# A hybrid Fourier and attention step: reciprocal on five columns, other chunks in one FFN, modulation loads on VectorE

## The chip, the cores and the metric

The kernel runs on one NeuronCore of a Trainium2 chip. The metric is device time in microseconds: the median over repeated executions, lower is better. Times inside the execution come from one profiled run.

## The reference

Two layers work on 640 tokens (512 latent, 128 prompt) of width 1024. Each is a half-step SwiGLU FFN, a token mixer (Fourier group beside multi-head latent attention) and a second half-step FFN; an RMSNorm closes the whole. Each part starts from a norm that is modulated by vectors of a conditioning input:

```
def _rmsnorm(x, g):
    y = x * rsqrt(mean(x * x, -1) + EPS);  return y * g
def _swiglu(h, wg, wu, wd):
    return (silu(h @ wg) * (h @ wu)) @ wd
mod = silu(c) @ w_mod[l] + b_mod[l]            # nine vectors of 1024 in a layer
sh1, sc1, g1, sh2, sc2, g2, sh3, sc3, g3 = split(mod, 9)
h = _rmsnorm(x, norm_ffn1) * (1 + sc1) + sh1
x = x + 0.5 * g1 * _swiglu(h, w_ffn1_gate, w_ffn1_up, w_ffn1_down)
... mixer with sh2, sc2, g2 ...
h = _rmsnorm(x, norm_ffn2) * (1 + sc3) + sh3
x = x + 0.5 * g3 * _swiglu(h, w_ffn2_gate, w_ffn2_up, w_ffn2_down)
```

D_FF is 2816, that is 22 blocks of 128 rows.

## The kernel before

Everything lies transposed: 128 features on the partitions, 640 tokens along the free axis. Each operand is split into a rounded part and a rest (hi on ScalarE, lo on VectorE, `lo_of`, L1610), and each product is three matmuls (`product`, L629). Five engine programs are written out by hand in one fixed order each, and wait for each other by semaphores.

There are four FFNs (`ffn_step`), called the first to the fourth here: step 0 and 1 in layer 0, 2 and 3 in layer 1, with a mixer between 0 and 1 and between 2 and 3. An FFN runs over 22 **pairs** (a block of gate and up weights). For a pair seven products P1 to P7 are made (a Strassen scheme of two by two), from whose sums VectorE forms gate and up (c11, c12, c21, c22). GpSimd adds the weights that the scheme needs (`weight_sums`, L589), ScalarE rounds them (`hi_a`, `hi_s`, `hi_34`, `hi_22`) and VectorE takes the rests (`lo_a`, `lo_s`, `lo_34`, `lo_22`).

The pairs come in four **chunks** of 6, 5, 6, 5 (`CHUNKS`, L61). After each chunk stands a **down phase**: eight output tiles, each with n pairs times six matmuls (`down_tiles`, L789); VectorE updates x with each tile (`update`), and splits the down weights three tiles ahead (`lo_down`). A tile may start in PSUM when the update three tiles before is done. After the update of the sixth tile VectorE does `lo_34` of the next chunk's first pair, which waits for ScalarE's `hi_34`, which waits for GpSimd's sums, which wait for the phase's last `lo_down`. In the last down phase of an FFN the next norm is prepared: scaled x, differences, squares. After the second FFN that is the long form, with `split_h` and `split_differences`.

**The norm.** h is used without its 1/rms; the gate and up sums are multiplied by it later. In the FFN's first pair TensorE adds the squares over the partitions by matmuls with ones (`norm_sum`, L654), ScalarE takes the root of all 640 columns (`rms`, L1172) and VectorE the reciprocal, 128x640 (`inverse`, L1709), in its order between `lo_s` of the next pair and `c21`. `up_scaled` and `gate_scaled` wait for it. The same three stand at the end of the kernel, followed by eight products that give y (L2137).

**Modulation.** A vector of 1024 is the sum of eight loads of w_mod, 128x1024 each, that come through two buffers `wm`; a load into a buffer is issued when the one two before it has been used. Each load is used either by TensorE (`mod_product`, four matmuls of a quarter of the array's columns) or by VectorE (`mod_part`, two instructions of 128x1024, one for each kind of token). Vectors of stage 0 are made during the pairs, all on TensorE. Those of stage 1, nine in all, are made in the down phases of the first three chunks of the first three FFNs: `TILE_ORDER` (L111) gives for each load its engine and its slot, the tile at which it is used. At the phase's end TensorE adds up what VectorE has gathered (`mod_sum`, L689), and waits for the last load before that.

Of the kernel before, what the change touches and what calls it, by code (L numbers as in the profile page):

```python
# [31 lines left out]
P = 128  # L32
# [28 lines left out]
CHUNKS = [6, 5, 6, 5]  # L61
FIRST = [0, 6, 11, 17, 22]
UNIT = KT // 2 * P
DOWN_MAX = CHUNKS[0] * P
# [38 lines left out]
def made(*vectors):  # L103
# [19 lines left out]
def load_order():  # L123

    loads = []
    for n, (_, c, stage, _, _) in enumerate(MADE):
        for k, by, slot in (TILE_ORDER[c] if stage else [(k, "PE", k // 2) for k in range(KT)]):
            loads.append((FIRST_MADE + n, k, by, slot))
    return loads
# [25 lines left out]
def chunk_of(t):  # L155

    c = max(n for n in range(4) if FIRST[n] <= t)
    return c, t == FIRST[c], t == FIRST[c + 1] - 1


def product_counts():

    counts, n = {}, 0
    for pair in range(FFNS * PAIRS):
        _, first, last = chunk_of(pair % PAIRS)
# [13 lines left out]
def up_bank(pair, name):  # L179

    f, t = divmod(pair, PAIRS)
    first = f * PAIRS + FIRST[chunk_of(t)[0]]
    return (DONE[pair, name] - DONE[first, "P1"]) % UP_BANKS
# [17 lines left out]
def tiles_before(pair):  # L201

    return (pair // PAIRS * 4 + chunk_of(pair % PAIRS)[0]) * KT
# [29 lines left out]
def build(nc, i, o):  # L233
    ctx = ExitStack()
    with ctx:  # L235
# [59 lines left out]
        with ExitStack() as ffn:  # L295
            t_hi, t_lo = sb("t_hi", [P, KT // 2, TW], F32R, ffn), sb("t_lo", [P, KT // 2, TW], F32R, ffn)
            a_hi, a_lo = sb("a_hi", [P, CHUNKS[0], T], F32R, ffn), sb("a_lo", [P, CHUNKS[0], T], F32R, ffn)
            wm = [sb(f"wm{n}", [P, D], F32, ffn) for n in range(2)]
# [69 lines left out]
        def root_of(nn):  # L368

            return std if nn % 3 == 1 else acc  # L370
# [32 lines left out]
        s_sum, s_std, s_rstd = sem("squares_summed"), sem("std_ready"), sem("rstd_ready")  # L403
        s_coef, s_half = sem("coefficients_ready"), sem("half_gates_ready")
# [38 lines left out]
        def _(sp):  # L443
# [45 lines left out]
            def down_load(f, c, j):  # L489
                last = f * PAIRS + FIRST[c + 1] - 1  # L490
# [6 lines left out]
                w, col = CHUNKS[c] * P, (c % 2) * CHUNKS[0] * P  # L497
                sp.dma_start(down_raw(j, w), i["w_down"][f // 2, f % 2, c // 2, ORDER[j], :, col:col + w]).then_inc(s_draw[j % 2], 16)

            def ffn_loads(f):  # L500
# [16 lines left out]
                for c in range(4):  # L517
                    for t in range(FIRST[c], FIRST[c + 1]):
                        if t + 2 < PAIRS or follows:
                            pair_load(g0 + t + 2)  # L520
                        if t == FIRST[c + 1] - 1:
                            for j in range(2):
                                down_load(f, c, j)
                        mod_loads(c, 0, t - FIRST[c])
# [42 lines left out]
        def _(pool):  # L567
# [21 lines left out]
            def weight_sums(pair):  # L589
# [9 lines left out]
                elif chunk_of(t)[1]:  # L599
# [24 lines left out]
        def _(pe):  # L624
# [35 lines left out]

            def arriving(nn, k):
# [52 lines left out]
            def up_product(g, name, cols, weights, xhi, xlo, before=None):  # L714

                b, n = up_bank(g, name), DONE[g, name]
                first = g - g % PAIRS + FIRST[chunk_of(g % PAIRS)[0]]
# [19 lines left out]
            def ffn_step(l, f, nn):  # L737
# [5 lines left out]
                def p1(g):  # L743
                    pe.wait_ge(s_loa, g + 1)
                    start = g == g0
                    c, first, _ = chunk_of(g - g0)
# [7 lines left out]
                def cycle(g, following, c, n):  # L754
# [15 lines left out]
                    if start:  # L770
                        norm_sum(nn)
# [4 lines left out]
                    if start:  # L776
                        pe.wait_ge(s_std, nn + 1)
# [6 lines left out]
                    pe.wait_ge(s_lo22, g + 1)  # L784
                    up_product(g, "P4", ext, unit(2), differences(t_hi, TB, TW), differences(t_lo, TB, TW))
                    if not start:
                        p3()

                def down_tiles(c):  # L789
                    n, d0, upd = CHUNKS[c], (step * 4 + c) * KT, xupd0 + c * KT  # L790
                    last = g0 + FIRST[c + 1] - 1
# [37 lines left out]
                for c in range(4):  # L829
                    tiles = range(FIRST[c], FIRST[c + 1])  # L830
# [266 lines left out]
            norm_sum(3 * DEPTH)  # L1097
# [3 lines left out]
        def _(act):  # L1101
# [29 lines left out]
            def hi_22(g):  # L1131
                if not fresh(g):
                    if chunk_of(g % PAIRS)[1]:
# [6 lines left out]
            def hi_s(g):  # L1140
# [4 lines left out]
                elif chunk_of(g % PAIRS)[1]:  # L1145
# [6 lines left out]
            def hi_34(g):  # L1152
                act.wait_ge(s_s4, g + 1)
                if not fresh(g):
                    if chunk_of(g % PAIRS)[1]:
# [6 lines left out]
            def hi_down(step, c, j):  # L1162
                n, d0, last = CHUNKS[c], (step * 4 + c) * KT, step * PAIRS + FIRST[c + 1] - 1
# [8 lines left out]
            def rms(nn):  # L1172
                act.wait_ge(s_sum, nn + 1)
                nc.scalar.activation(root_of(nn), pair(3), ACT.Sqrt, scale=1.0 / D, bias=eps[:, 0:1]).then_inc(s_std, 1)  # L1174
# [73 lines left out]
            def a_part(g):  # L1248
                act.wait_ge(s_prod, g + 1)
                t = g % PAIRS  # L1250
                nc.scalar.activation(a_hi[:, t - FIRST[chunk_of(t)[0]], :], prod, ACT.Copy).then_inc(s_ahi, 1)

            def ffn_step(l, f, nn):
# [3 lines left out]
                def cycle(g, c, n):  # L1257
                    first, last = g == g0 + FIRST[c], g == g0 + FIRST[c + 1] - 1
# [23 lines left out]
                for c in range(4):  # L1282
                    tiles = range(FIRST[c], FIRST[c + 1])
# [286 lines left out]
            rms(3 * DEPTH)  # L1570
# [3 lines left out]
        def _(dve):  # L1574
# [93 lines left out]
            def mod_part(e, k):  # L1668

                n, last = load_number(e, k), MADE[e - FIRST_MADE][0] * PAIRS + FIRST[MADE[e - FIRST_MADE][1] + 1] - 1  # L1670
# [38 lines left out]
            def inverse(nn):  # L1709

                dve.wait_ge(s_std, nn + 1)
                for n in range(2):
                    ins = nc.vector.reciprocal(halves(rstd)[n], halves(root_of(nn))[n])  # L1713
                ins.then_inc(s_rstd, 1)

# [25 lines left out]
            def lo_down(step, c, j):  # L1741
                n, d0 = CHUNKS[c], (step * 4 + c) * KT
# [57 lines left out]
            def a_rest(g):  # L1800
                dve.wait_ge(s_prod, g + 1)
                dve.wait_ge(s_ahi, g + 1)
                k = g % PAIRS - FIRST[chunk_of(g % PAIRS)[0]]
                lo_of(a_lo[:, k, :], prod, a_hi[:, k, :]).then_inc(s_alo, 1)

            def ffn_step(l, f, nn):
# [3 lines left out]
                def cycle(g, c, n):  # L1810
                    first, last = g == g0 + FIRST[c], g == g0 + FIRST[c + 1] - 1
# [14 lines left out]
                    if g == g0:  # L1826
                        c12(g)
                    if not first:
# [7 lines left out]
                    if g == g0:  # L1836
                        inverse(nn)
# [11 lines left out]
                for c in range(4):  # L1849
                    tiles = range(FIRST[c], FIRST[c + 1])  # L1850
# [19 lines left out]
                    summed = dict((slot, k) for k, slot in loads_of(vector_of(step, c, 1), "DVE"))  # L1870
                    for k in range(KT):
                        if k in summed:
                            mod_part(vector_of(step, c, 1), summed[k])
# [260 lines left out]
            inverse(3 * DEPTH)  # L2134
            dve.wait_ge(s_rstd, 3 * DEPTH + 1)
            for k in range(KT):
                stt(out=x[:, k, :], in0=x[:, k, :], scalar=gains[:, 3 * DEPTH, k:k + 1], in1=rstd,  # L2137
# [101 lines left out]
```

## Time and profile before

| | us |
|---|---|
| median of 3 runs | 2805.75 |
| lowest, highest | 2805.73, 2806.52 |
| the profiled execution | 2804.43 |
| its span, first to last instruction | 2802.6 |
| TensorE busy | 2706.6 |
| VectorE busy | 2028.6 |
| ScalarE busy | 1207.3 |
| GpSimd busy | 645.7 |

The span is what the trace covers; the profiled execution's time is 1.8 us longer. PE is TensorE, PEld its weight loads, DVE is VectorE, ACT ScalarE, POOL GpSimd, SP the queue that issues transfers. A fp32 matmul appears as two records. In a timeline a bracket at the end of a row gives how long the engine had been idle and what ended it; rows of the same kind are merged (xN). Instructions of an engine overlap a little, so a start of the next row can lie before the end of the last.

### The profile page before, as it was taken

The page shows a single profiled execution, that of the slowest core. Times are in us where ns is not written, and L with a number is a line of the kernel's source. Part 1 is how long each engine was busy: PE and PEld are TensorE (multiplying, and loading weights), DVE is VectorE, ACT ScalarE, POOL GpSimd, SP SyncE. Part 2 cuts the span into 40 slices and gives each one's busy share as a digit, 9 for nine tenths or more (in the row PEclk, how much of TensorE's full clock was granted, in tenths as well). Part 3 has the DMA queues.
Part 4 walks back from the last instruction along what each step waited for, and adds up shares of the span by engine and source line. Part 5 has one row for each costly group of instructions (what it writes and reads, how often), then busy time and mean ns, then how long its engine had stood idle before and what let it go on. Part 6 is the DMA issues. An engine that isn't in the chain of part 4 may idle for free. (4 is left out here: it accounts for less than half of the span.)

```text
span 2802.6 us, 44300 instructions
## 1 busy us (share of the span) xinstructions
PE 2706.6 (97%) x17812; PEld 2541.7 (91%) x17812; DVE 2028.6 (72%) x2657; ACT 1207.3 (43%) x1881; POOL 645.7 (23%) x323
## 2 busy tenths in 40 slices
PE   5999999999999999999979999999999999999997
PEld 3899999977799989999979999999778998999997
DVE  6878778766534887887988778787664358776866
ACT  5523434556523542342554334255564235433433
POOL 1322423012100132241222323220220002242240
PEclk9999999999999999999989999999999999999999
DMA  6445432210121343423224444322101212212212
GB/s 237 138 134 165 145 120 76 76 55 25 43 82 62 106 140 116 136 84 121 94 82 145 144 155 147 110 73 62 49 31 57 79 64 78 96 61 83 101 51 76
DMA packets 86444, 272.98 MB, mean 97 GB/s; under 512 B 8737, under 2 KB 10017, under 8 KB 86113
## 3 DMA queue, kind: packets, MB, share of 16 engines
q1 hardware_dynamic: 84800, 265.60, 28.8%
q10 hardware_dynamic: 1440, 4.56, 0.4%
q8 instruction: 142, 2.33, 0.3%
q14 instruction: 62, 0.50, 0.1%
HBM read 267.21 MB, written 2.92 MB: 96 GB/s over the span
## 5 line engine op out<-in xcount | busy, mean ns | idle before, releaser
L604 POOL TENSOR_TENSOR sums_raw<-raw_pairs 128x1024 f32<-128x1024 f32 x88 | 237.9, 2703 | 1644.5 <-DVE weights_lo L1611 1122.1
L632 PE MATMUL ps<-h_hi,weights_hi 128*128 128x322 f32 (+1 forms) x1408 | 451.2, 320 | 38.1 <-DVE weights_lo L1611 18.1
L636 PE MATMUL ps<-h_hi,weights_lo 128*128 128x322 f32 (+1 forms) x1408 | 441.7, 314 | 0.0
L634 PE MATMUL ps<-h_lo,weights_hi 128*128 128x322 f32 (+1 forms) x1408 | 441.1, 313 | 0.0
L1611 DVE TENSOR_TENSOR weights_lo<-sums_raw,weights_hi 128x1024 fp32r<-128x1024 f32 (+2 forms) x304 | 337.2, 1110 | 57.6 <-ACT weights_hi L1170 28.6
L632 PE MATMUL ps<-t_hi,weights_hi 128*128 128x322 f32 (+1 forms) x1056 | 332.6, 315 | 3.0 <-DVE weights_lo L1611 2.7
L636 PE MATMUL ps<-t_hi,weights_lo 128*128 128x322 f32 (+1 forms) x1056 | 328.9, 311 | 0.0
L634 PE MATMUL ps<-t_lo,weights_hi 128*128 128x322 f32 (+1 forms) x1056 | 328.0, 311 | 0.0
L632 PE MATMUL ps<-a_hi,weights_hi 128*128 128x320 f32 x1408 | 323.9, 311 | 0.7 <-DVE weights_lo L1611 0.7
L632 PEld LDWEIGHTS ps<-h_hi,weights_hi 128*128 128x128 f32 x1408 | 269.4, 191 | 59.6 <-DVE weights_lo L1611 34.8
L636 PE MATMUL ps<-a_hi,weights_lo 128*128 128x320 f32 x1408 | 321.0, 309 | 0.0
L634 PE MATMUL ps<-a_lo,weights_hi 128*128 128x320 f32 x1408 | 321.0, 309 | 0.0
L634 PEld LDWEIGHTS ps<-h_lo,weights_hi 128*128 128x128 f32 x1408 | 270.2, 192 | 0.3
L636 PEld LDWEIGHTS ps<-h_hi,weights_lo 128*128 128x128 f32 x1408 | 270.3, 192 | 0.0
L632 PEld LDWEIGHTS ps<-a_hi,weights_hi 128*128 128x128 f32 x1408 | 234.2, 188 | 11.1 <-issue 9.9
L1611 DVE TENSOR_TENSOR weights_lo<-raw_pairs,weights_hi 128x1024 fp32r<-128x1024 f32 (+1 forms) x176 | 241.6, 1374 | 0.0
L634 PEld LDWEIGHTS ps<-a_lo,weights_hi 128*128 128x128 f32 x1408 | 235.2, 188 | 0.0
L636 PEld LDWEIGHTS ps<-a_hi,weights_lo 128*128 128x128 f32 x1408 | 235.2, 188 | 0.0
L1583 DVE TENSOR_TENSOR mix_w_lo<-raw,mix_w_hi 128x1024 fp32r<-128x1024 f32 (+3 forms) x92 | 132.9, 1444 | 136.8 <-ACT mix_w_hi L1109 134.7
L1149 ACT ACTIVATE weights_hi<-sums_raw 128x1024 fp32r<-128x1024 f32 x88 | 93.3, 1061 | 296.3 <-POOL sums_raw L608 197.0
L1170 ACT ACTIVATE weights_hi<-sums_raw 128x640 fp32r<-128x640 f32 (+1 forms) x128 | 101.1, 790 | 266.3 <-PE ps L636 239.0
L632 PEld LDWEIGHTS ps<-t_hi,weights_hi 128*128 128x128 f32 x1056 | 199.8, 189 | 15.8 <-issue 11.9
(261 smaller groups left out, 5683.1 us busy)
## 6 DMA issues: line engine op xcount, KB each, us to landing
raw_pairs<-in_w_up SPq DMA_DIRECT2D x87, 1024.0 KB, 5.0
wm<-in_w_mod SPq DMA_DIRECT2D x88, 512.0 KB, 3.9
sums_raw<-in_w_down SPq DMA_DIRECT2D x64, 384.0 KB, 3.3
raw<-in_w_merge SPq DMA_DIRECT2D x32, 704.0 KB, 4.1
wm<-in_w_mod SPq DMA_DIRECT2D x80, 256.0 KB, 3.1
sums_raw<-in_w_down SPq DMA_DIRECT2D x64, 320.0 KB, 2.9
raw<-in_w_in SPq DMA_DIRECT2D x16, 512.0 KB, 3.6
raw<-in_w_out SPq DMA_DIRECT2D x16, 512.0 KB, 3.4
```

Source lines behind the costliest of these rows:

```text
L604: nc.gpsimd.tensor_tensor(sums_raw[:, UNIT:3 * UNIT].rearrange("p (s c) -> p s c", s=2), w.rearrange("p (s c) -> p s c", s=2)[:, :, 0:UNIT ...
L632: nc.tensor.matmul(out, whi, v, start=first, stop=False)
L634: nc.tensor.matmul(out, whi, v, start=False, stop=False)
L636: mm = nc.tensor.matmul(out, wlo, v, start=False, stop=last)
L1149: nc.scalar.activation(weights_hi[:, 3 * UNIT:5 * UNIT], sums_raw[:, 2 * UNIT:4 * UNIT], ACT.Copy).then_inc(s_his, 1)
L1170: nc.scalar.activation(weights_hi[:, w:w + n * P], down_raw(j, n * P), ACT.Copy).then_inc(s_dhi, 1)
L1583: tt(w_lo[s][:, 0:w], raw[s][:, 0:w], w_hi[s][:, 0:w].bitcast(F32), ALU.subtract).then_inc(s_split, 1)
L1611: return tt(out, whole, hi.bitcast(F32), ALU.subtract)
```

## The change

It has three parts. **One:** in the FFNs and at the end (not in the mixers) the partition sum of squares is made with the squares as weights and one column of ones as the moving operand, so that it lands as 128 tokens by 5 columns. Root and reciprocal are taken of these 128x5. ScalarE then scales the identity by each column (five instructions), TensorE spreads the result over all partitions with two matmuls, and ScalarE copies it to SBUF; at the end VectorE's products read it from PSUM. TensorE's modulation loads of the FFN's first pair move behind P4. **Two:** the second FFN has chunks of 5, 6, 5, 6. **Three:** down phases of six pairs have all eight loads on VectorE (slots 1, 2, 3, 3, 4, 5, 6, 7), those of five pairs six on VectorE and two on TensorE.

```diff
-CHUNKS = [6, 5, 6, 5]
+SIZES = [[6, 5, 6, 5], [5, 6, 5, 6], [6, 5, 6, 5], [6, 5, 6, 5]]
...
-TILE_ORDER = {c: [(0, "DVE", 1), (1, "DVE", 2), (6, "PE", 3), (2, "DVE", 3), (3, "DVE", 4), (7, "PE", 5), (4, "DVE", 5), (5, "DVE", 6)]
-              for c in (0, 2)}
-TILE_ORDER[1] = [(0, "DVE", 1), (4, "PE", 2), (1, "DVE", 2), (5, "PE", 3), (2, "DVE", 4), (6, "PE", 5), (3, "DVE", 5), (7, "PE", 6)]
+TILE_ORDER = {6: [(k, "DVE", (1, 2, 3, 3, 4, 5, 6, 7)[k]) for k in range(KT)],
+              5: [(0, "DVE", 1), (1, "DVE", 2), (6, "PE", 3), (2, "DVE", 3), (3, "DVE", 4), (7, "PE", 5), (4, "DVE", 5), (5, "DVE", 6)]}
...
+            def norm_columns(nn):
+
+                pe.wait_ge(s_acc, (nn + 1) * (KT + 1))
+                for b in range(T // P):
+                    mm = nc.tensor.matmul(bank(6, b, b + 1), token_block(acc, b), ones[:, 0:1], start=True, stop=True)
+                mm.then_inc(s_sum, 1)
+
+            def norm_rows(n):
+
+                pe.wait_ge(s_diag, n + 1)
+                for v, out in zip(halves(acc), halves(pair(3))):
+                    mm = nc.tensor.matmul(out, ones[:], v, start=True, stop=True)
+                mm.then_inc(s_rows, 1)
...
                     if start:
-                        norm_sum(nn)
+                        norm_columns(nn)
                     pe.wait_ge(s_lo34, g + 1)
                     up_product(g, "P7", HALF, unit(6), first_half(h_hi, 0), first_half(h_lo, 0))
                     if following:
                         p1(g + 1)
                     if start:
-                        pe.wait_ge(s_std, nn + 1)
+                        norm_rows(step)
+                    else:
+                        mods(c, n)
+                    pe.wait_ge(s_lo22, g + 1)
+                    up_product(g, "P4", ext, unit(2), differences(t_hi, TB, TW), differences(t_lo, TB, TW))
+                    if start:
+                        pe.wait_ge(s_rstd, nn + 1)
+                        mods(c, n)
...
+            def root_columns(nn):
+                act.wait_ge(s_sum, nn + 1)
+                nc.scalar.activation(root_cols[:], bank(6, 0, T // P), ACT.Sqrt, scale=1.0 / D,
+                                     bias=eps[:, 0:1]).then_inc(s_std, 1)
+
+            def diagonal(n):
+                act.wait_ge(s_rcol, n + 1)
+                for b in range(T // P):
+                    ins = nc.scalar.activation(token_block(acc, b), ident[:], ACT.Copy, scale=root_cols[:, b:b + 1])
+                ins.then_inc(s_diag, 1)
+
+            def rows_copy(n):
+                act.wait_ge(s_rows, n + 1)
+                nc.scalar.activation(rstd, pair(3), ACT.Copy).then_inc(s_rstd, 1)
...
                     if g == g0:
-                        rms(nn)
+                        root_columns(nn)
...
+                    elif g == g0:
+                        diagonal(step)
+                        hi_s(g + 1)
+                        copy_a1(g + 1)
+                        rows_copy(step)
...
+            def inverse_columns(nn, n):
+
+                dve.wait_ge(s_std, nn + 1)
+                nc.vector.reciprocal(root_cols[:], root_cols[:]).then_inc(s_rcol, 1)
...
                     if g == g0:
                         c12(g)
+                        inverse_columns(nn, step)
...
-                    if g == g0:
-                        inverse(nn)
                     c21(g)
...
-            inverse(3 * DEPTH)
-            dve.wait_ge(s_rstd, 3 * DEPTH + 1)
+            inverse_columns(3 * DEPTH, FFNS)
+            dve.wait_ge(s_rows, FFNS + 1)
```

## Rows read from the trace of the kernel before

**Rows 1.** The page, part 1: busy time, share and instructions by engine

```profile
PE 2706.6 (97%) x17812; PEld 2541.7 (91%) x17812; DVE 2028.6 (72%) x2657; ACT 1207.3 (43%) x1881; POOL 645.7 (23%) x323
```

**Rows 2.** Timeline of TensorE, starts of an FFN: start, length, engine, line, operation

```profile
64.30 1.07 PE L672 MATMUL ps<-wm,cond 128*32 128x256 f32 x16
73.44 0.41 PE L632 MATMUL ps<-h_hi,weights_hi 128*128 128x320 f32 x1 [0.81 <-DVE weights_lo L1611]
78.90 0.60 PE L632 MATMUL ps<-h_hi,weights_hi 128*128 128x322 f32 x1 [3.42 <-DVE weights_lo L1611]
...
2364.90 0.41 PE L632 MATMUL ps<-h_hi,weights_hi 128*128 128x320 f32 x1 [2.00 <-DVE weights_lo L1611]
2370.36 0.64 PE L632 MATMUL ps<-h_hi,weights_hi 128*128 128x322 f32 x1 [2.69 <-DVE weights_lo L1611]
```

**Rows 3.** Timeline of VectorE and ScalarE at the start of the first FFN

```profile
64.71 4.16 DVE L1713 RECIPROCAL r_one<-tmp 128x320 f32<-128x320 f32 x2
68.78 0.43 DVE L1777 TENSOR_TENSOR tmp<-ps,tmp 128x322 f32<-128x322 f32 x1
...
67.38 0.64 ACT L1137 ACTIVATE weights_hi<-raw_pairs 128x512 fp32r<-128x512 f32 x1 [2.54 <-PE ps L636]
```

**Rows 4.** Busy time by stretch: us, each engine, granted clock, DMA

```profile
79.00:82.00 3.00, 3.00 (x12) 3.00 (x12) 2.96 (x5) 0.00 (x0) 0.98 (x1) 0.50 0.00 0
148.00:182.00 34.00, 34.00 (x239) 32.72 (x237) 27.06 (x32) 5.30 (x6) 6.71 (x3) 1.00 0.48 150
...
587.00:591.00 4.00, 3.24 (x10) 2.69 (x11) 3.97 (x6) 1.95 (x4) 0.00 (x0) 0.57 0.39 131
960.00:968.00 8.00, 6.10 (x40) 5.57 (x39) 7.25 (x13) 4.41 (x8) 1.60 (x1) 1.00 0.54 218
985.00:994.00 9.00, 6.05 (x31) 4.45 (x32) 6.61 (x9) 2.24 (x3) 3.88 (x3) 0.62 0.03 6
```

**Rows 5.** Timeline of TensorE: waits in a mixer and between FFNs

```profile
587.45 0.51 PE L632 MATMUL ps<-mix_w_hi,f_hi 128*128 128x256 f32 x1 [1.93 <-DVE uv_lo L1611]
...
962.31 0.41 PE L632 MATMUL ps<-h_hi,weights_hi 128*128 128x322 f32 x1 [1.71 <-DVE h_lo L1611]
...
1425.59 0.61 PE L632 MATMUL ps<-h_hi,weights_hi 128*128 128x322 f32 x1 [9.18 <-issue]
1436.53 0.42 PE L632 MATMUL ps<-t_hi,weights_hi 128*128 128x322 f32 x1 [2.66 <-DVE weights_lo L1611]
```

**Rows 6.** Timeline of VectorE and GpSimd, first down phase (six pairs, six loads)

```profile
148.13 1.01 DVE L1719 SCALAR_TENSOR_TENSOR x<-ps,half_g,x 128x512 f32<-128x512 f32 x2 [2.53 <-PE ps L636]
149.95 1.41 DVE L1679 TENSOR_SCALAR tmp<-wm,cond 128x1024 f32<-128x1024 f32 x2
...
159.80 2.48 DVE L1681 SCALAR_TENSOR_TENSOR tmp<-wm,cond,tmp 128x1024 f32<-128x1024 f32 x2 [2.49 <-DMA wm<-in_w_mod]
...
168.39 2.40 POOL L604 TENSOR_TENSOR sums_raw<-raw_pairs 128x1024 f32<-128x1024 f32 x1 [43.50 <-DVE weights_lo L1611]
...
170.14 3.97 DVE L1681 SCALAR_TENSOR_TENSOR tmp<-wm,cond,tmp 128x1024 f32<-128x1024 f32 x2 [1.89 <-DMA wm<-in_w_mod]
176.39 1.23 DVE L1611 TENSOR_TENSOR weights_lo<-sums_raw,weights_hi 128x1024 fp32r<-128x1024 f32 x1 [1.36 <-ACT weights_hi L1159]
182.23 1.01 DVE L1719 SCALAR_TENSOR_TENSOR x<-ps,half_g,x 128x512 f32<-128x512 f32 x2 [1.30 <-PE ps L636]
```

**Rows 7.** Chain of work that ended last, its end: start, length, what

```profile
2786.85 1.36 PE ps L658 x4
...
2789.06 4.17 DVE r_one L1713 x2
```

**Rows 8.** The same chain, one pair of matmuls in a down tile

```profile
2764.17 0.29 PE ps L634 x2
```

**Rows 9.** ScalarE by line and shape: busy us, mean ns of one

```profile
L1214 ACT ACTIVATE tmp<-x,scale_a 128x128 f32<-128x128 f32 x32 | 12.4, 387 | 0.0
...
L1485 ACT ACTIVATE nm<-small 128x5 fp32r<-128x5 f32 x16 | 3.2, 202 | 1.7 <-DVE small L2088 1.7
```

More of the change, by code:

```diff
@@ L125, in load_order @@
     loads = []
-    for n, (_, c, stage, _, _) in enumerate(MADE):
-        for k, by, slot in (TILE_ORDER[c] if stage else [(k, "PE", k // 2) for k in range(KT)]):
+    for n, (f, c, stage, _, _) in enumerate(MADE):
+        for k, by, slot in (TILE_ORDER[SIZES[f][c]] if stage else [(k, "PE", k // 2) for k in range(KT)]):
             loads.append((FIRST_MADE + n, k, by, slot))
@@ L152, in sums_made, with chunk_of @@
     return sum(stage for _, _, stage, _, _ in MADE[:e - FIRST_MADE + 1])
-def chunk_of(t):
-    c = max(n for n in range(4) if FIRST[n] <= t)
-    return c, t == FIRST[c], t == FIRST[c + 1] - 1
+FIRSTS = [[sum(sizes[:c]) for c in range(5)] for sizes in SIZES]
+def chunk_of(pair):
+    first, t = FIRSTS[pair // PAIRS], pair % PAIRS
+    c = max(n for n in range(4) if first[n] <= t)
+    return c, t == first[c], t == first[c + 1] - 1
 def product_counts():
@@ L164, in product_counts @@
     for pair in range(FFNS * PAIRS):
-        _, first, last = chunk_of(pair % PAIRS)
+        _, first, last = chunk_of(pair)
         early, late = ([("P3", pair)], []) if pair % PAIRS == 0 else ([], [("P3", pair)])
@@ L181, in up_bank @@
     f, t = divmod(pair, PAIRS)
-    first = f * PAIRS + FIRST[chunk_of(t)[0]]
+    first = f * PAIRS + FIRSTS[f][chunk_of(pair)[0]]
     return (DONE[pair, name] - DONE[first, "P1"]) % UP_BANKS
@@ L201, in tiles_before @@
 def tiles_before(pair):
-    return (pair // PAIRS * 4 + chunk_of(pair % PAIRS)[0]) * KT
+    return (pair // PAIRS * 4 + chunk_of(pair)[0]) * KT
 def down_slot(j, n):
@@ L489, in down_load @@
             def down_load(f, c, j):
-                last = f * PAIRS + FIRST[c + 1] - 1
+                last = f * PAIRS + FIRSTS[f][c + 1] - 1
                 n = (f * 4 + c) * KT + j
@@ L745, in p1 @@
                     start = g == g0
-                    c, first, _ = chunk_of(g - g0)
+                    c, first, _ = chunk_of(g)
                     if first:
@@ L776, in cycle, with mods @@
                     if start:
-                        pe.wait_ge(s_std, nn + 1)
+                        norm_rows(step)
[6 more added lines that the diff above has]
+                        mods(c, n)
+                    if not start:
+                        p3()
+                def mods(c, n):
                     if n == 0 and c and vector_of(step, c - 1, 1):
@@ L783, in cycle @@
                             mod_turn(vector_of(step, c, 0))
[L784 to L787, printed above, removed]
                 def down_tiles(c):
-                    n, d0, upd = CHUNKS[c], (step * 4 + c) * KT, xupd0 + c * KT
-                    last = g0 + FIRST[c + 1] - 1
+                    n, d0, upd = SIZES[step][c], (step * 4 + c) * KT, xupd0 + c * KT
+                    last = g0 + FIRSTS[step][c + 1] - 1
                     def part(j, ks):
@@ L829, in ffn_step @@
                 for c in range(4):
-                    tiles = range(FIRST[c], FIRST[c + 1])
+                    tiles = range(FIRSTS[step][c], FIRSTS[step][c + 1])
                     p1(g0 + tiles[0])
@@ L1257, in cycle @@
                 def cycle(g, c, n):
-                    first, last = g == g0 + FIRST[c], g == g0 + FIRST[c + 1] - 1
+                    first, last = g == g0 + FIRSTS[step][c], g == g0 + FIRSTS[step][c + 1] - 1
                     following = g + 1 < FFNS * PAIRS and not fresh(g + 1)
@@ L1810, in cycle @@
                 def cycle(g, c, n):
-                    first, last = g == g0 + FIRST[c], g == g0 + FIRST[c + 1] - 1
+                    first, last = g == g0 + FIRSTS[step][c], g == g0 + FIRSTS[step][c + 1] - 1
                     following = g + 1 < FFNS * PAIRS and not fresh(g + 1)
@@ L1869, in ffn_step @@
                     d0 = (step * 4 + c) * KT
-                    summed = dict((slot, k) for k, slot in loads_of(vector_of(step, c, 1), "DVE"))
+                    summed = loads_of(vector_of(step, c, 1), "DVE")
                     for k in range(KT):
-                        if k in summed:
-                            mod_part(vector_of(step, c, 1), summed[k])
+                        for load, slot in summed:
+                            if slot == k:
+                                mod_part(vector_of(step, c, 1), load)
                         dve.wait_ge(s_dused, d0 + k + 1)
```

58 lines of the change are left out of this document (32 added, 26 removed).

## The prediction

> **What bounds the kernel now.** I began with busy time by engine. TensorE is busy for 2706.6 of 2802.6 us [rows 1]. Where its queue is never empty, 239 matmul records pass in a stretch of 34 us at the full clock, and no other engine's speed matters there. What can be won lies in work that TensorE does and others could do, in the 96 us in which it stands still, and in stretches at the lower clock. The timeline of TensorE with its idle brackets shows where it stands. I read three places.
>
> First, the start of each FFN. The second pair of the first one waits 0.81 us at 73.44 and 3.42 us at 78.90 [rows 2]; the second and third FFN show the same pair of waits, the fourth has 2.00 and 2.69 us. The release is each time a split of weights on VectorE. It is late because VectorE holds a reciprocal of 4.16 us, and the sum that TensorE's P4 feeds starts only behind it, at 68.78 [rows 3]. The clock falls with these waits: from 79 to 82 us it is 0.50 and only 12 matmul records pass in 3 us, from 985 to 994 it is 0.62 [rows 4].
>
> Second, the passage from the second FFN to the third. TensorE stands 9.18 us up to 1425.59 and 2.66 us up to 1436.53 [rows 5], since VectorE and ScalarE prepare the next h between the last updates.
>
> Third, the end: four matmul records from 2786.85, one square root, 4.17 us of reciprocal, then the products for y [rows 7].
>
> In the down phases, where modulation loads are summed, TensorE does not wait at all (34.00 busy of 34 us, [rows 4]). That is the place to distrust: VectorE is busy 27.06 us there, and the change gives it more.
>
> **The modulation loads.** Nine vectors are made in down phases, three in each of the first, second and third FFN. Before, a phase of six pairs has six loads on VectorE and two on TensorE, one of five pairs has four and four. After, these are eight and none, six and two. The five-pair phases of the first and third FFN gain two loads each, the six-pair ones two each, and in the second FFN the middle phase goes from four to eight: 6 + 6 + 4 = 16 loads leave TensorE. What one costs: two matmuls take 0.29 us [rows 8], so a tile of six pairs (36 matmuls) takes 5.28 us and one of five 4.40. From the end of the first tile to that of the last a six-pair phase should take 0.88 + 6 x 5.28 = 32.6 us; the updates that wait for these ends start at 148.13 and 182.23, 34.1 us apart [rows 6]. The two loads make the difference, 0.78 us each. **16 x 0.78 = -12.5 us.**
>
> Now VectorE's side, counted from its first update (148.13 = 0). Update and next weight split take 1.82 us, the first load 1.33 (1.41 less the overlap), a later one 2.40 (2.48 less the overlap) [rows 6]. With eight loads, five updates, five splits and five loads end at 5 x 1.82 + 1.33 + 4 x 2.40 = 20.0 us. GpSimd's weight sums wait for the last of these splits and begin at 168.39, 20.3 us, already now [rows 6], so they don't move: VectorE used to wait for a load here (2.49 us at 159.80), which now arrives while it works. The sums overlap a load, which then takes 3.97 instead of 2.48 us (170.14). ScalarE's rounding follows them, and VectorE's split of it starts at 176.39, 28.3 us, after a wait [rows 6]. Behind it in VectorE's order now stand a load, an update and a load: 28.3 + 1.14 + 2.40 + 0.93 + 2.40 = 35.1 us. TensorE's sum over the loads waits for the last, and TensorE is there at 32.6. It waits 2.5 us. For five pairs with six loads the same count gives the last split at 19.6 (the third load lands at 11.4, 4.3 us after its slot comes free), the sums' result at 27.7, the last load at 31.2, against TensorE's 0.88 + 6 x 4.40 + 2 x 0.78 = 28.8: 2.4 us. There are five phases of the first kind and four of the second: **5 x 2.5 + 4 x 2.35 = +21.9 us.** Bounds: if GpSimd finished as fast as its uncontended instructions the wait would be 1.5 us shorter, if landings took 5 us, 0.7 longer: +8 to +28.
>
> **Chunks 5, 6, 5, 6 in the second FFN.** The last down phase gets six pairs, 8 x 0.88 = 7.0 us more matmuls under the same preparation. VectorE's chain moves back, since the first tile ends 1.76 us later (two times 0.88); I estimate that 1.1 us of this reach it, as VectorE is busy when that tile ends. Five splits are wider by a sixth, 0.13 us each. Together 1.8 us. The 9.18 us shrink to about 4 to 5, **-5.2 us** (0 if GpSimd's sums collide more with the preparation, -7 at best).
>
> **The norm at an FFN's start.** Removed: 4.16 us of reciprocal on VectorE, and on TensorE four records of 320 columns (1.36 us, [rows 7]). Added: ten records of one column; no row shows such, so I bound them between 0.6 us (they keep up with the densest row, [rows 4], at less than half of a 320-column record) and 1.9 us (each as slow as a full record of these, and a half of one above), and take 1.0, nearer to the dense rows. Then a root of 128x5 (0.20 us, [rows 9]), a reciprocal of five columns (0.16 us, an estimate from 2.1 us for 320 columns plus a fixed part), five copies of 128x128 (0.39 each, [rows 9]), two matmuls of 320 columns (1.3 us) before P4, and one copy of 640 columns (0.8 us, as the root of 640 that fits between 2788.21 and 2789.06, [rows 7]). ScalarE's next rounding (`hi_s`) starts up to 2 us later, but its split is wanted only by P6 of the next pair, behind P4 and P2. The two modulation loads of that cycle (1.07 us for 16 records at 64.30, some 1.2 with their gaps, [rows 2]) move behind P4. So P4 ends 1.3 - 0.3 - 1.2 = -0.2, that is 0.2 us earlier, and its sum no longer waits for the reciprocal (1.4 us from 67.38, where ScalarE was released by P4, to 68.78, [rows 3]). Everything that TensorE waited for is 1.6 us earlier in the first three FFNs. The fourth has no loads to move: P4 ends 1.0 us later there, and 0.4 us are left. **3 x 1.6 + 0.4 = -5.2 us** (-2 to -7). What remains to wait is 0.81 + 3.42 - 1.6 - 1.0 = 1.6 us, the last 1.0 being the moved loads, in one place; in the fourth FFN 2.7.
>
> **The clock.** At the lower of its two levels (1.2 and 2.4 GHz) a matmul record starts every 0.25 us or a little more in place of 0.147 [rows 4, 8], so a microsecond spent there costs some 0.45. After the wait of the first FFN it was there for at least these 3 us, after that of the second, by 2 x 0.38 x 9 us, for 6.8, of which 5.9 are work; the third is like the first. That is 1.5 + 2.7 + 1.5 = 5.7 us of loss. A wait of 1.71 us at 962.31 did not lower it, one of 1.93 us at 587.45 did (0.57 granted, [rows 4, 5]). With 1.6 us left the first three FFNs should keep it: **-5.7 us**, and -0.5 for the fourth. But the new waits of 2.4 and 2.5 us lie on the wrong side. One drop like the first FFN's costs 1.5 us. I take five of nine, for the new waits are longer than the one that showed a drop, but come singly: **+7.7 us** (0 to +13.8).
>
> The Trainium skill, TensorE: Matmul & The Clock Gate, section on HAM oscillation, says that only idle gaps longer than any of the new ones bring the clock down. The row at 587.45 speaks against it here. By that rule the nine waits would cost no clock.
>
> **The end.** From 2786.85 to 2793.23 are 6.4 us [rows 7]. The new chain: 1.0 + 0.2 + 0.16 + 5 x 0.34 (0.39 less the overlap) + 1.3 and five hand-overs of 0.04 = 4.5 us. The eight products then read PSUM; I take nothing for that, and up to 0.1 us each as the bound. **-1.9 us** (-0.8 to -2.9).
>
> Sum: -12.5 + 21.9 - 5.2 - 5.2 - 6.2 - 1.9 + 7.7 = -1.4 us against the profiled execution's 2804.4 (span 2802.6 and 1.8 around it), which is 1.3 us under the median of the runs. That gives 2803 us.
>
> **Rivals.** (a) VectorE keeps up: the waits at the sums don't come, and with them no clock loss. For it speaks that VectorE is busy 27 of 34 us and is fed by waits for loads; against it, that GpSimd's sums pin the order at 28.3 us. It would give 2804.4 - 12.5 - 5.2 - 5.2 - 6.2 - 1.9 = 2773 us. (b) The waits come, the clock stays: 2804.4 - 9.1 = 2795 us. For it: each wait stands alone in 30 us of dense work. Against it: 587.45. By that rule of the Trainium skill this is the outcome. (c) Slower. The clock falls at each of the nine sums and stays low as in the second FFN, at 2.7 us each: +24.3 in place of +7.7, 2820 us; with one short drop each, 2809. It is slower than before from seven short drops, or four long ones. For it: the sum's own matmuls fill a quarter of the array's columns right after the wait. (d) The norm's shorter wait still lowers the clock at the FFN starts: 2803 + 5.7 = 2809 us.
>
> **How the numbers follow.** Forecast 0.40, own range 2797 to 2809; (a) 0.12, (b) 0.22, (c) 0.18, (d) 0.08. A measurement can tell 0.2%, 5.6 us, from no change. Below 2800 lie (a), (b) and a tenth of the forecast, 0.38; above 2811 lie (c) and a part of (d) with the forecast's edge, 0.22; 0.40 between. The range reaches from half of the way to (a) down to (c)'s middle: 2786 to 2815.
>
> **What would show it.** In the changed kernel's TensorE timeline: nine waits of 2 to 3 us ahead of the modulation sums, released by VectorE's products over wm (right), or none (a). Granted clock of 1.00 in the 15 us after the starts of the first three FFNs; one wait of some 1.6 us there. A wait near 5 us before the third FFN. First square root to first product at the end in 3.5 us. If the chunk phases show no waits or GpSimd's sums begin later than 20 us into them, the sum is wrong.

## The result, and the profile after

The changed kernel takes **2815.94 us** (2809.97 to 2817.66, 7 runs) against 2805.02 (2803.23 to 2806.52, 7 runs) for the one before on the same chip: a ratio of 1.0037 [1.0027, 1.0047]. It is slower, by more than the 0.2% that can be told from no change, and lies 0.9 us above my range. The profiled execution has a span of 2814.1 us, 11.5 more than before.

The busy line of its page, which answers to [rows 1]:

```profile
PE 2710.1 (96%) x17734; PEld 2551.5 (91%) x17734; DVE 2043.2 (73%) x2684; ACT 1216.3 (43%) x1910; POOL 646.3 (23%) x323
```

TensorE has less work and is busy 3.5 us longer: busy time counts a matmul at the lower clock with its longer duration. The timeline of TensorE ahead of the nine sums over the loads, in brackets the wait:

```profile
181.48 1.07 PE L717 MATMUL ps<-tmp,cond 128*32 128x256 f32 x16 [2.92 <-DVE tmp L1731]
290.13 1.07 PE L717 MATMUL ps<-tmp,cond 128*32 128x256 f32 x16 [2.45 <-DVE tmp L1731]
417.17 1.07 PE L717 MATMUL ps<-tmp,cond 128*32 128x256 f32 x16 [2.87 <-DVE tmp L1731]
1076.98 1.52 PE L717 MATMUL ps<-tmp,cond 128*32 128x256 f32 x16 [2.52 <-DVE tmp L1731]
1200.79 1.93 PE L717 MATMUL ps<-tmp,cond 128*32 128x256 f32 x16 [2.85 <-DVE tmp L1731]
1305.61 1.47 PE L717 MATMUL ps<-tmp,cond 128*32 128x256 f32 x16 [2.29 <-DVE tmp L1731]
1569.95 1.93 PE L717 MATMUL ps<-tmp,cond 128*32 128x256 f32 x16 [2.99 <-DVE tmp L1731]
1680.85 1.23 PE L717 MATMUL ps<-tmp,cond 128*32 128x256 f32 x16 [2.08 <-DVE tmp L1731]
1809.40 1.07 PE L717 MATMUL ps<-tmp,cond 128*32 128x256 f32 x16 [2.87 <-DVE tmp L1731]
```

Nine waits of 2.08 to 2.99 us, 23.8 us in all, each released by VectorE's product over `wm`; in the trace of the kernel before no such wait stands ahead of these sums. The first phase of six pairs on VectorE and GpSimd, which answers to [rows 6]:

```profile
146.04 1.01 DVE L1774 SCALAR_TENSOR_TENSOR x<-ps,half_g,x 128x512 f32<-128x512 f32 x2 [2.53 <-PE ps L641]
...
166.15 4.61 DVE L1731 SCALAR_TENSOR_TENSOR tmp<-wm,cond,tmp 128x1024 f32<-128x1024 f32 x2
166.38 3.30 POOL L609 TENSOR_TENSOR sums_raw<-raw_pairs 128x1024 f32<-128x1024 f32 x1 [43.59 <-DVE weights_lo L1659]
...
174.40 1.23 DVE L1659 TENSOR_TENSOR weights_lo<-sums_raw,weights_hi 128x1024 fp32r<-128x1024 f32 x1 [2.72 <-ACT weights_hi L1186]
175.54 2.48 DVE L1731 SCALAR_TENSOR_TENSOR tmp<-wm,cond,tmp 128x1024 f32<-128x1024 f32 x2
177.94 1.00 DVE L1774 SCALAR_TENSOR_TENSOR x<-ps,half_g,x 128x512 f32<-128x512 f32 x2
178.86 2.47 DVE L1731 SCALAR_TENSOR_TENSOR tmp<-wm,cond,tmp 128x1024 f32<-128x1024 f32 x2
```

GpSimd's sums begin 20.3 us into the phase (166.38 less 146.04), as before. VectorE waits 2.72 us for the rounding that follows them, and behind the split stand a load, an update and a load. TensorE ran out of matmuls at 178.56; the last load ends at 181.33.

What the waits do to the clock is in the busy time by stretch (us, then each engine's busy time and count, the granted clock, DMA share, GB/s), which answers to [rows 4]:

```profile
77.00:80.00 3.00, 3.00 (x16) 2.67 (x19) 2.97 (x5) 0.07 (x1) 0.85 (x1) 0.56 0.00 0
148.00:178.00 30.00, 30.00 (x207) 30.00 (x206) 27.18 (x30) 3.60 (x4) 6.74 (x3) 1.00 0.49 145
415.00:418.00 3.00, 0.83 (x16) 0.50 (x16) 3.00 (x5) 0.97 (x2) 0.00 (x0) 1.00 0.00 0
418.00:422.00 4.00, 4.00 (x23) 3.83 (x17) 1.68 (x2) 0.83 (x2) 2.71 (x2) 0.59 0.20 51
1569.00:1577.00 8.00, 7.05 (x39) 5.87 (x40) 3.46 (x5) 0.83 (x2) 4.85 (x3) 0.57 0.64 216
```

Behind the wait up to 417.17 the granted clock is 0.59 of full over 4 us; behind the one up to 1569.95 it is 0.57 over 8 us. Behind six of the nine sums the clock goes to its lower level, for 3.4 us each time and for 6.8 at 1569.95: 23.8 us, of which 0.45 is lost, 10.7 us.

The waits at the FFN starts and at the passage to the third FFN, which answer to [rows 2] and [rows 5]:

```profile
76.76 0.42 PE L637 MATMUL ps<-h_hi,weights_hi 128*128 128x322 f32 x1 [1.96 <-DVE weights_lo L1659]
992.23 0.41 PE L637 MATMUL ps<-h_hi,weights_hi 128*128 128x322 f32 x1 [1.97 <-DVE weights_lo L1659]
1431.15 0.60 PE L637 MATMUL ps<-h_hi,weights_hi 128*128 128x322 f32 x1 [4.65 <-issue]
1442.09 0.41 PE L637 MATMUL ps<-t_hi,weights_hi 128*128 128x322 f32 x1 [2.67 <-DVE weights_lo L1659]
1465.21 0.42 PE L637 MATMUL ps<-h_hi,weights_hi 128*128 128x322 f32 x1 [1.97 <-DVE weights_lo L1659]
2382.18 0.64 PE L637 MATMUL ps<-h_hi,weights_hi 128*128 128x322 f32 x1 [3.15 <-DVE weights_lo L1659]
```

One wait of 1.97 us is left of two in the first three FFNs, and 4.65 us of 9.18 at the passage. The clock still fell in the first FFN (0.56 in 77 to 80) and, for 3.4 us from 1466.6, in the third; of these three only the second kept it. In the fourth it was at the lower level for 6.8 us, where it had been so for 10.2 before. And the norm, first in the stream of the first FFN, then at the end:

```profile
58.86 1.17 PE L670 MATMUL ps<-ones,tmp 128*128 128x1 f32 x10
...
63.52 1.24 PE L677 MATMUL ps<-tmp,ones 128*128 128x320 f32 x4
...
2798.80 1.28 PE L670 MATMUL ps<-ones,tmp 128*128 128x1 f32 x10 [2.73 <-DVE tmp L1700]
2800.11 0.27 ACT L1205 ACTIVATE small<-ps,small 128x5 f32<-128x5 f32 x1 [0.92 <-PE ps L670]
2800.41 0.19 DVE L1769 RECIPROCAL small<-small 128x5 f32<-128x5 f32 x1 [1.67 <-ACT small L1205]
2800.64 1.57 ACT L1211 ACTIVATE tmp<-ident,small 128x128 f32<-128x128 f32 x5 [0.26 <-DVE small L1769]
2802.26 2.50 PE L677 MATMUL ps<-tmp,ones 128*128 128x320 f32 x4 [2.18 <-ACT tmp L1211]
2804.79 1.67 DVE L2192 SCALAR_TENSOR_TENSOR x<-x,gains,ps 128x640 f32<-128x640 f32 x2 [4.19 <-PE ps L677]
```

The four matmuls of 320 columns take 2.50 us at the end and 1.24 in the stream. From the first one-column matmul to the first product are 5.99 us, in place of 6.4.

### The profile page after: what moved, and what is told of

The parts are those of the page before. It is cut to its first block and busy times, and to the rows that moved or that the text cites. A ratio compares the mean times of both kernels' runs of the same rounds, so it can differ in the third digit from the quotient of the medians.

```text
span 2814.1 us, 44212 instructions
## 1 busy us (share of the span) xinstructions
PE 2710.1 (96%) x17734; PEld 2551.5 (91%) x17734; DVE 2043.2 (73%) x2684; ACT 1216.3 (43%) x1910; POOL 646.3 (23%) x323
## 5 line engine op out<-in xcount | busy, mean ns | idle before, releaser
L1659 DVE TENSOR_TENSOR weights_lo<-raw_pairs,weights_hi 128x1024 fp32r<-128x1024 f32 (+1 forms) x176 | 234.2, 1332 | 0.0
L637 PEld LDWEIGHTS ps<-t_hi,weights_hi 128*128 128x128 f32 x1056 | 199.8, 189 | 14.8 <-issue 10.7
```

Of the source, the lines that this page charges most:

```text
L637: nc.tensor.matmul(out, whi, v, start=first, stop=False)
L1659: return tt(out, whole, hi.bitcast(F32), ALU.subtract)
```

## The experiments

The kernel before had medians of 2804.6 to 2805.5 us beside them; each ratio is against its own. In the first experiment differences of ratios are given in us of 2805, in the others differences of medians. The interval of one ratio reaches 2.5 to 4 us to either side, that of a difference of two some 4 to 5.5.

**One part at a time.** The first kernel has the changed norm and chunks with the loads as before, the second the changed norm alone, the third the loads alone on the kernel before (where VectorE's program, as in the changed kernel, also takes two loads in one slot).

```diff
 # e1_loads_as_before, on the changed kernel
-TILE_ORDER = {6: [(k, "DVE", (1, 2, 3, 3, 4, 5, 6, 7)[k]) for k in range(KT)],
-              5: [... six on DVE, two on PE ...]}
+TILE_ORDER = {6: [... six on DVE, two on PE ...],
+              5: [... four on DVE, four on PE ...]}
 # e2_only_norm: this, and
-SIZES = [[6, 5, 6, 5], [5, 6, 5, 6], [6, 5, 6, 5], [6, 5, 6, 5]]
+SIZES = [[6, 5, 6, 5], [6, 5, 6, 5], [6, 5, 6, 5], [6, 5, 6, 5]]
```

> The changed kernel, but with the modulation loads shared out as before (six of eight on VectorE in six-pair phases, four in five-pair ones). Theory W, that the excess is TensorE's wait ahead of the modulation sums and the clock that falls with it: the nine waits (23.8 us in the changed kernel's profile) vanish, some 10 us of clock loss with them, and 16 loads of 0.78 us return: 2815.9 - 23.8 - 10 + 12.5 = 2795 us. Rival N, that the new norm with its extra TensorE records and later clock drops is what costs: above 2806 us.

> Only the norm is changed; chunks and loads as before. W: the FFN starts give back what the changed kernel's trace shows, 2.1 + 4.0 + 1.4 + 1.8 = 9.3 us, and the end 0.4: 2795 us. N: 2806 us or more. The difference to the run before is the chunks' part: W expects that 5, 6, 5, 6 in the second FFN gives 5 us by itself, so that this run is 5 us slower than that one or the norm gives less than its trace shows.

> The kernel before, with only the modulation loads changed: all eight on VectorE in six-pair phases, six in five-pair ones (18 loads moved, as the chunks are 6, 5, 6, 5 in each FFN). W: six waits of about 2.8 and three of about 2.3 us, 24 us, and 10 us of clock, less 18 x 0.78: about 2825 us. N: the loads are a gain, 2791 to 2800 us.

Measured: 2793.41 us, ratio 0.9959 [0.9945, 0.9974]; 2798.10 us, 0.9974 [0.9964, 0.9985]; 2827.71 us, 1.0079 [1.0064, 1.0094]. So the norm gives -7.3 us, the chunks another -4.2, and the loads cost +22: measured +22.2 alone, and +21.9 from the first kernel to the whole change. The parts add up: -7.3 - 4.2 + 21.9 = +10.4. The loads alone turn the change into a loss. The chunks' 4.2 us are within the interval of that difference; for them speaks the trace, where the wait at the passage is 4.5 us shorter. In the trace of the third kernel nine waits stand again at the sums, 2.07 to 3.02 us long, and six of them have the clock fall behind them.

**Are the waits' costs the waits or the clock?** Twenty matmuls of 256 columns, whose results nobody reads, are put ahead of each sum, into the wait.

```diff
                     if e:
+                        for _ in range(20):
+                            nc.tensor.matmul(bank(7, 256, 512), h_hi[:, 0, 0:P], h_hi[:, 0, 0:256], start=True, stop=True)
                         mod_sum(e)
```

> The changed kernel with 20 extra matmuls of 256 columns (2.1 us, their result is used by nothing) ahead of each modulation sum, in the wait. Theory C, that the waits cost twice, once as time and once through the clock that falls after them: the sum starts no later, the granted clock stays at 1.00 around all nine sums, and the 7 stretches of 3.4 us at the lower level that six of them showed go: 2815.9 - 7 x 1.5 = 2805 us. Rival: the clock falls for the sums' own narrow matmuls, or its fall costs nothing that is not hidden: 2816 us, as the changed kernel.

Measured: 2803.75 us, 0.9994 [0.9985, 1.0003]. The kernel does more and is 12.2 us faster (the two profiled executions are 8.9 us apart). Its busy time by stretch, and TensorE's timeline ahead of the sum that stood at 417.17:

```profile
415.00:418.00 3.00, 3.00 (x26) 2.95 (x24) 3.00 (x5) 1.58 (x2) 0.00 (x0) 1.00 0.00 0
418.00:422.00 4.00, 3.54 (x34) 2.88 (x33) 3.13 (x5) 0.68 (x2) 1.34 (x1) 1.00 0.02 4
```

```profile
415.60 2.56 PE L854 MATMUL ps<-h_hi 128*128 128x256 f32 x20
418.62 1.07 PE L717 MATMUL ps<-tmp,cond 128*32 128x256 f32 x16 [0.46 <-DVE tmp L1733]
```

The sum still starts 3 us behind the last down matmul, since VectorE's last load ends no earlier; but the 4 us behind it hold 34 matmul records at a granted clock of 1.00, where the changed kernel had 23 at 0.59. None of the nine sums has a fall behind it, though their own narrow matmuls are unchanged; so these did not cause it. The time of the waits themselves, some 24 us, is still lost, only filled.

**Can the wait be hidden?** The sum moves behind P1 and P2 of the next chunk's first pair.

```diff
                     up_product(g, "P2", ext, unit(1), ...)
+                    if n == 0 and c and vector_of(step, c - 1, 1):
+                        mod_sum(vector_of(step, c - 1, 1))
...
-                    if e:
-                        mod_sum(e)
```

> The changed kernel, with TensorE's modulation sum moved behind P1 and P2 of the next chunk's first pair (3.5 us of matmuls that don't need the loads). W: the nine waits and their clock loss go, 2815.9 - 23.8 - 10 = 2782 us. A rival V, that VectorE is simply late at these phase ends and TensorE would wait for it at the next place anyway (P6, P3 or the next P1): 2805 us or more, with the waits found in front of other products.

Measured: 2805.69 us, 1.0000 [0.9991, 1.0010]. That is 10 us less than the changed kernel, a third of the 34 that theory W expected, and what rival V gave. TensorE's timeline at the end of the second phase:

```profile
289.65 0.61 PE L637 MATMUL ps<-h_hi,weights_hi 128*128 128x322 f32 x1 [3.80 <-DVE x L1774]
```

The wait is nearly gone in the phases of six pairs (0.45 to 0.53 us) and has only moved in those of five, where 2.95 to 3.80 us now stand ahead of P1. P1 wants the seventh update of x, and that is queued on VectorE behind the last load. Now the place at which TensorE needs VectorE is an update, and no move of the sum helps. All four of these waits go with a granted clock of 0.50, for 6.8 us twice and 3.4 twice.

That says where loads can go: with the sum moved, the two additional ones of a six-pair phase are hidden, those of a five-pair phase are not. The next two kernels have eight loads in six-pair phases and four (as before) in five-pair ones, once with the sum moved and once with it in its old place.

```diff
 # e8_six_only_p2 (with the sum behind P2), e9_six_only (with it in its old place)
-              5: [... six on DVE, two on PE ...]}
+              5: [... four on DVE, four on PE ...]}
```

> Eight loads on VectorE in six-pair phases only, five-pair phases shared four and four as before, and the sums behind P1 and P2. Against the run with the loads as before (2793.4) ten loads of 0.78 us leave TensorE and no wait should come: 2785.6 us. If VectorE is late in the six-pair phases too, the gain is eaten: 2793 us or more.

> As the run with eight loads in six-pair phases only, but the sums at their old place, at the end of the phase. Theory W: five waits of 2.5 to 3 us ahead of them, 14 us, and three or four drops of the clock, 5 us, on top of 2785.6: 2805 us. If the waits only move a loss that comes anyway: 2786 us.

Measured: 2789.24 us, 0.9945 [0.9932, 0.9957], against 2809.42 us, 1.0014 [1.0005, 1.0023]. The five sums of the second are the ones that wait; its first, and the first P1 of a new chunk in the other:

```profile
181.14 1.07 PE L717 MATMUL ps<-tmp,cond 128*32 128x256 f32 x16 [3.03 <-DVE tmp L1731]
```

```profile
178.44 0.38 PE L637 MATMUL ps<-h_hi,weights_hi 128*128 128x322 f32 x1 [0.56 <-DVE x L1774]
```

Five waits of 2.85 to 3.03 us are 14.6 us, and 17 us at the lower clock behind four of them (3 x 3.4 and 6.8) another 7.7; the difference between the two kernels is 20.2 us. The version with the sum moved beats the kernel before by 16.0 us. It missed its own forecast of 2785.6 by 3.6 us: against the kernel with the loads as before (2793.41) the ten loads gave 4.2 us of the 7.8 expected, and the intervals of the two overlap. So hiding the loads took their cost away; that they then gain is not shown clear of the noise.

**Is it VectorE's order?** The last loads of a phase go ahead of the split of the summed weights, into the time in which VectorE waits for it.

```diff
-TILE_ORDER = {6: [(k, "DVE", (1, 2, 3, 3, 4, 5, 6, 7)[k]) for k in range(KT)],
-              5: [..., (4, "DVE", 5), (5, "DVE", 6)]}
+TILE_ORDER = {6: [(k, "DVE", (1, 2, 3, 3, 4, 5, 5, 6)[k]) for k in range(KT)],
+              5: [..., (4, "DVE", 5), (5, "DVE", 5)]}
```

> The changed kernel with other slots: in six-pair phases the last loads at 5, 5 and 6 (was 5, 6, 7), in five-pair ones the last at 5 (was 6), so that at most one load stands behind VectorE's split that waits for GpSimd's sums. If the order around that split is what makes VectorE late (theory O): by the same count the last load ends at 31.8 against TensorE's 32.6 in six-pair phases, no wait; in five-pair phases at 28.3 against 28.8, with 1.4 us left ahead of P1 for the seventh update: 2815.9 - 23.8 - 10 + 4 x 1.4 = 2788 us. Rival L, that the landing of the loads or VectorE's sum of work is the bound: 2808 us or more.

Measured: 2796.71 us, 0.9971 [0.9960, 0.9981]. Its timeline at the end of the first two phases:

```profile
180.94 1.07 PE L717 MATMUL ps<-tmp,cond 128*32 128x256 f32 x16 [1.21 <-DVE tmp L1731]
...
292.09 0.39 PE L637 MATMUL ps<-h_hi,weights_hi 128*128 128x322 f32 x1 [1.90 <-DVE x L1774]
```

The waits become 1.21 to 1.28 us in the five phases of six pairs and 1.40 to 1.90 in the four of five, 13.0 us together, and behind none of them does the clock fall. From the changed kernel's time that predicts 2815.9 - (23.8 - 13.0) - 10.7 = 2794.4 us. Theory O had expected no waits and 2788 us, rival L 2808 or more; the outcome lies between. The new order took away 10.8 of the 23.8 us of waits. In the six-pair phases VectorE then stands idle for at most 0.2 us from its first update on, so there the rest is the amount of its work. In the five-pair phases it still waits for a load to land, here for 3.32 us and in the three others for 1.93 to 1.95, ahead of the last two loads:

```profile
282.49 6.48 DVE L1731 SCALAR_TENSOR_TENSOR tmp<-wm,cond,tmp 128x1024 f32<-128x1024 f32 x4 [3.32 <-DMA wm<-in_w_mod]
```

So in those phases rival L holds in part.

**What did the norm's part lack?** The best version so far gets matmuls, whose results nobody reads, into the waits at the FFN starts and at the end. In its first form those at the starts stand one pair too early.

```diff
 # e10_starts_filled, on e8_six_only_p2
+            def keep_busy(n):
+                for _ in range(n):
+                    nc.tensor.matmul(bank(7, 256, 512), h_hi[:, 0, 0:P], h_hi[:, 0, 0:256], start=True, stop=True)
...
+                    if start:
+                        keep_busy(24 if step == 3 else 16)
                     if following:
                         p1(g + 1)
...
+            keep_busy(24)
             norm_columns(3 * DEPTH)
+            keep_busy(18)
             norm_rows(FFNS)
 # e11_second_filled: "if start:" is "if g == g0 + 1:"
```

> The kernel of e8_six_only_p2 (2789.24 us), with matmuls of 256 columns, whose results nobody reads, put into the waits that the norm's new form leaves: 16 ahead of the second pair's P1 in the first three FFNs (1.7 of the 1.97 us), 24 in the fourth (2.6 of 3.15), and at the end 24 ahead of the one-column matmuls and 18 between these and the four that spread the result. C (what my sum had too small there is the clock): no stretch at the lower clock begins within 4 us of those second pairs, where e8_six_only_p2 had one in the first and one in the fourth FFN, 1.5 us each; at the end the ten one-column matmuls take 1.2 us instead of 1.76, the four of 320 columns 1.25 instead of 2.50, and the first product follows by as much earlier: about 2784 us. Rival (the four matmuls are slow there for another reason, as their operand has just been written, and the falls at the starts come from the whole first pair): they stay at 2.50 us, the falls come all the same, 2789 us or more.

Measured: 2798.36 us, 0.9976 [0.9967, 0.9985], 9.1 us slower than without. The cycle in which they stood had no wait, so they delayed P1 and the spreading of the norm, and the wait came as before:

```profile
78.05 0.42 PE L637 MATMUL ps<-h_hi,weights_hi 128*128 128x322 f32 x1 [1.96 <-DVE weights_lo L1667]
```

That makes its total useless for the question; its end answers a part of it (the four matmuls took 1.34 us).

> As e10_starts_filled, but the matmuls at the starts now stand where TensorE really waits: in the second pair's cycle, ahead of the next pair's P1 (e10_starts_filled had them one pair too early; the waits of 1.96 us stayed and TensorE came 2 us later). The matmuls at the end as there. C (the rest that my sum had too small is the clock): in place of the waits of 1.97 and 3.15 us ones of 0.3 to 0.6 us, no stretch at the lower clock within 4 us behind them, where e8_six_only_p2 had one in the first and one in the fourth FFN, and the end 1.6 us shorter as in e10_starts_filled (1.28 and 1.34 us for the ten and the four matmuls): 2789.2 - 2 x 1.5 - 1.6 = 2784.6 us. Rival (falls come wherever the engine was not full, and filling these places only moves them): as many stretches at the lower clock as e8_six_only_p2 has, 2787.6 us.

Measured: 2782.62 us, 0.9923 [0.9909, 0.9936], 6.6 us faster than without and the fastest kernel here. Its five runs lie between 2780.27 and 2789.68 us, so the time alone does not tell C (2784.6) from its rival (2787.6); the clock in the trace does. Busy time by stretch at the first start and the timeline at the end, first two fences without the filling matmuls (e8_six_only_p2), then two with them:

```profile
70.00:90.00 20.00, 18.03 (x120) 16.27 (x119) 15.54 (x20) 10.09 (x15) 8.75 (x4) 0.91 0.47 174
```

```profile
2776.90 2.50 PE L677 MATMUL ps<-tmp,ones 128*128 128x320 f32 x4 [2.18 <-ACT tmp L1211]
```

```profile
70.00:90.00 20.00, 19.93 (x146) 18.95 (x146) 16.73 (x20) 11.10 (x16) 9.21 (x5) 1.00 0.53 187
```

```profile
2773.29 1.34 PE L681 MATMUL ps<-tmp,ones 128*128 128x320 f32 x4
```

The waits at the starts are 0.33 us or less, no start of an FFN's second pair has the clock fall behind it now (from 60 us to the last update of x the trace has four stretches at the lower level, where the kernel without the filling has eight), and the four matmuls take 1.34 us in place of 2.50. The operand fresh from ScalarE is not what slowed them: it is as fresh here.

## Why the prediction was wrong

My sum was -1.4 us; the medians say +10.9, which is 12.3 more. The step that failed is the clock: +7.7 us at the sums was too small by 3.0, of the 5.7 us that I took back at the FFN starts 3.0 stayed lost, and at the end I priced four matmuls at the full clock, 1.2 us too low. That makes 7.2 of the 12.3 us. Waits that were longer than forecast add 1.9 us at the sums and 1.6 at the starts. Step by step:

- **The loads.** The mechanism held, to the place: GpSimd's start at 20.3 us, the order load, update, load behind the split, the end of the last load. The six-pair waits were 2.85 to 2.99 us against 2.5, the five-pair ones 2.08 to 2.52 against 2.4: 23.8 us for 21.9. TensorE's six-pair phase is short by what I said: from 146.04 to 178.56 are 32.5 us (32.6). The last load ends at 35.3 us into the phase (35.1); the rest is 0.15 us from there to TensorE, which I had not counted.
- **The clock at the sums.** I counted five of nine falls at 1.5 us, +7.7; it fell at six, once for twice as long, +10.7 by the trace. The experiment with the waits filled puts it at 12.2 us, give or take 4.
- **The chunks.** The wait of 4.65 us was forecast as 4 to 5. The measured -4.2 us compare kernels with the old loads, where the new chunks put two more loads on TensorE (five-pair phases have four there, six-pair ones two), 2 x 0.78 = 1.6 us; without that it is -5.8, for -5.2, give or take 5.
- **The loads' net** on the same basis is 21.9 + 1.6 = +23.5 us, for -12.5 + 21.9 + 7.7 = +17.1. Of the 6.4 us missing, 1.9 are the waits and 3.0 the clock at the sums. The mixers of the profiled execution are at the lower clock for 13.6 us, 6.8 more than before (3.1 us of loss), though the change touches nothing there; with the loads as before they are so for 17.0 us, with the norm alone for 3.4. Where these fall changes from kernel to kernel, and I have no term for it.
- **The norm at the starts.** I forecast one wait of 1.6 us with the clock kept; it is 1.97, and 3.15 for 2.7 in the fourth. The 1.97 sits just where the clock may fall: it did in the first and third FFN, 3.0 us of my 5.7 that stayed lost. Rival (d) had this, for all three FFNs, with 0.08.
- **The end.** Ten one-column matmuls took 1.28 us (1.0 forecast), the copies 1.57 (1.7). But I priced the four matmuls at the full clock, 1.3 us, right behind two waits, and they took 2.50. The end gave 0.4 us in place of 1.9. In the kernel with the norm alone the clock was low before the first of the ten, which took 2.30 us, and its end took 7.0 us, longer than the 6.4 before the change. The norm's part came to -7.3 us, for -13.3; of these 6 us the clock at the starts and the end explain 4.5, and the longer waits at the starts (0.4 us in each of the four FFNs) the other 1.6.

So most of the miss is one mis-sized term: the clock, at the sums, at the starts and at the end, each time taken too mildly. Of the rivals (c), slower, came nearest, with 2809 to 2820 us; I gave it 0.18. The row at 587.45 [rows 5] had told me that 1.93 us can be enough; five of nine was a compromise with 962.31. The trace of the kernel before held more: the same wait in the second layer's mixer, 1.93 us up to 1969.82, was followed by the lower level as well, and each of the three waits of 3.42 us at an FFN start had it beside it.

```profile
1970.00:1973.40 3.40, 3.06 (x10) 2.50 (x10) 3.40 (x5) 1.92 (x3) 0.00 (x0) 0.50 0.55 154
```

My range ended at the middle of (c), with falls of up to nine sums in it but none of the other losses in the same case. The errors of one cause add up, and a range built from single cases leaves that out.

The rule of the Trainium skill, TensorE: Matmul & The Clock Gate, section on HAM oscillation, by which only longer gaps bring the clock down, would have kept it at all nine sums and given rival (b), 2795 us. The runs speak against it: six of the nine gaps of 2.08 to 2.99 us had the clock at its lower level behind them (0.59 and 0.57 in the two stretches shown above), and filling all nine gave 12.2 us back.

## What to carry to other kernels

Work taken off the bottleneck engine goes onto another engine's queue, and it counts where the bottleneck next needs that queue. Count the queue up to that point, in order. If the bottleneck would come too early, move the consumer later (20.2 us here, for five sums) or the moved work ahead of the last stretch, and check that the next consumer isn't queued behind it too. A wait of 2 us or more on TensorE should be priced with the clock that may fall behind it, here half as much again on the average of nine. Where a wait can't be hidden, matmuls that fill it, put exactly at the waiting instruction, can pay: 12.2 us at nine sums, 6.6 at the starts and the end, while one pair too early they cost 9.1.

## What the runs showed of the hardware

- A single wait of 2.07 to 3.03 us ahead of a sum at a phase's end was followed by a stretch at the lower clock in 16 of 23 cases (the changed kernel 6 of 9, the loads alone 6 of 9, the six-pair loads alone 4 of 5), and one of 2.95 to 3.80 us ahead of P1 in four of four. Waits of 1.21 to 1.90 us at the phases' ends had none in nine. Those of 1.96 to 1.98 us at the FFN starts had one in 17 of 27 (nine kernels with three each), and none with the wait filled. So the same wait gives either outcome, and what decides between them stays open. In a mixer a wait of 1.62 us and one of 0.91 us soon behind it were followed by a granted clock of 0.50 from 592.8 to 596.2 in the changed kernel, and by none in three others; so 1.9 us is no safe bound.
- Ten matmul records of one column take 1.17 us in the stream and 1.28 at the end: 0.12 us each, hardly less than the 0.147 from start to start of records of 320 columns. At the lower clock, in the kernel with the norm alone, they take 2.30 us, 0.23 each.

```profile
2779.18 2.30 PE L670 MATMUL ps<-ones,tmp 128*128 128x1 f32 x10 [2.73 <-DVE tmp L1700]
```
